# The V sums of two token tiles taken from whole 128-row blocks of the V table, loaded by SyncE three in flight

## The diff under test

The V sums are made in three ways. Tiles 0 and 1 keep the V gathers of before. For tiles 2 and 3 (`DENSE`) a full 128 x 16384 weight matrix is built in SBUF: for each token VectorE makes two 128x128 one-hot matrices (the expert's index above and below its lowest 7 bits; the first carries the weights), TensorE multiplies them to 128x128 weights, ScalarE copies those out; then each of the 128 blocks of 128 rows of V is loaded once by SyncE into a ring slot, and TensorE multiplies it with the weights of both tiles, in four PSUM banks. For the last tile V is gathered per pick of all tokens and VectorE sums it (`item`). The ring's order is one list, at most three block loads are under way, and the weight matrix lies over the projections' weights, so all of it comes behind the mixer. `ENDS` goes from (24, 66, 132, 195, 257) to (24, 60, 117, 171, 224); residuals of tiles 1 to 3 are stored to HBM and loaded back; one query block fewer stays in SBUF (`Q_KEPT` 6 to 5).

```diff
-ENDS = (24, 66, 132, 195, 257)
+ENDS = (24, 60, 117, 171, 224)
+FRONT = ENDS[-1]
+V0_FROM, V0_END = 24, 134
+V1_FROM, V1_FRONT = 140, 64
...
+def late_steps():
+    out = [("weights", WEIGHED_LATE), ("prep", 0), ("weigh", WEIGHED_LATE)]
+    number, q = FRONT, PICKS + V1_FRONT
+    for k in range(QUADS // 2):
+        out += [("unit", number), ("quad", 2 * k), ("add", q), ("unit", number + 1), ("quad", 2 * k + 1), ("add", q + 1)]
+        number, q = number + 2, q + 2
+    out += [("unit", number), ("unit", number + 1), ("prep", 1)]
+    number += 2
+    for k in range(QUADS // 2, QUADS):
+        out += [("unit", number), ("quad", 2 * k), ("add", q), ("quad", 2 * k + 1), ("add", q + 1)]
+        number, q = number + 1, q + 2
...
+    out += [("squares", 1), ("init", 0)]
+    gathers = []
+    for n in range(number, UNITS * TILES):
+        gathers += [("unit", n), None]
+    gathers += [("gelu_last", 0), ("gated_last", 0), ("finish", 1)]
+    gathers += [("item", p) for p in range(PICKS)]
+    blocks, ahead = 0, len(gathers) - 8
+    for i, one in enumerate(gathers):
+        if one:
+            out.append(one)
+        while blocks < KEYS - LAST_BLOCKS and (blocks + 1) * ahead <= (i + 1) * KEYS:
+            out.append(("block", blocks))
...
# SyncE
+            for n in range(KEYS):
+                place = PLACE["d", n]
+                kind, of = RING[place - SLOTS]
+                if kind == "u":
+                    sp.wait_ge(dot_ok, of + 1)
...
+                if n >= WB:
+                    sp.wait_ge(d_done, n - WB + 1)
+                sp.dma_start(row_slot[place % SLOTS], a["v"][KEYS * n:KEYS * n + KEYS, :]
+                             ).then_inc(wblk_in[(ring_base(TILES) + n) % WB], 16)
...
# TensorE
+            def dense_quad(c):
...
+                for i in range(4):
+                    n = 4 * c + i
+                    pe.wait_ge(oh_ok, n + 1)
+                    mm(bank[:, i, :], one_hot[:, n % OH, 1, :], one_hot[:, n % OH, 0, :], start=True, stop=True
+                       ).then_inc(mm_dense, 1)
...
+            def add_block(n, j):
+                place, at = PLACE["d", n], ring_base(TILES) + n
+                pe.wait_ge(wblk_in[at % WB], 16 * (at // WB + 1))
+                for half in range(2):
+                    last = mm(F[2 * j + half][:, :], dense[j][:, n, :], row_slot[place % SLOTS][:, 512 * half:512 * half + 512],
+                              start=False, stop=(n == KEYS - 1), skip_group_check=True)
+                return last
...
# VectorE
+            def dense_quad(c):
...
+                    v.tensor_scalar(one_hot[:, n % OH, 0, :], iota, picks_t[j][:, 1, tok:tok + 1],
+                                    picks_t[j][:, 0, tok:tok + 1], ALU.is_equal, ALU.mult)
+                    v.tensor_scalar(one_hot[:, n % OH, 1, :], iota, picks_t[j][:, 2, tok:tok + 1], None, ALU.is_equal
+                                    ).then_inc(oh_ok, 1)
...
+            def item(p):
...
+                v.scalar_tensor_tensor(acc[:, :], row_slot[place % SLOTS], dots[:, SAMPLE, p:p + 1],
+                                       acc[:, :] if p else hbuf[:, :], ALU.mult, ALU.add).then_inc(dot_ok, 1)
```

More of the change, by code:

```diff
@@ L42 @@
 NGROUPS = TILES * PICKS // GROUP
+PAIR_TILES = 2
+DENSE = (2, 3)
+Y_ORDER = (0, 1, 4, 2, 3)
+EIDX_OF = (0, 1, 0, 1, 2)
 PAIRED = (0, 2)
@@ L46 @@
 SLOTS = 14
-Q_KEPT = 6
+Q_KEPT = 5
 HELD = min(SLOTS, HP - Q_KEPT)
@@ L50 @@
 G_AT = 4
-LAG = 16
 SCALE = float(QD) ** -0.5
@@ L81 @@
 WEIGHED_AT = {0: {("project", 17): 0},
[L82 to L86, removed]
+              1: {("attend", 4): 1, ("gates", 1): 2},
+              2: {("query", 3): 3, ("project", 19): 4},
+              3: {("w_o", 1): 5},
+              4: {("w_o", 0): 6}}
+WEIGHED_LATE = 7
 def ring_first(t):
@@ L112, in steps_of @@
     for step, i, share in stages_of(t):
+        g = WEIGHED_AT[t].get((step, i))
+        if g is not None:
+            out.append(("weights", g, 0))
         out.append((step, i, share))
-        if (step, i) in WEIGHED_AT.get(t, {}):
-            out.append(("weigh", WEIGHED_AT[t][(step, i)], 1))
+        if g is not None:
+            out.append(("weigh", g, 1))
     return out
@@ L187, in group_at, with sets_before @@
     return g - 1 if at == 0 and 1 <= g <= NGROUPS else None
[L190 to L203, removed]
+def sets_before(number):
+    if number <= V0_END:
+        return max(0, round(PICKS * (number - V0_FROM) / (V0_END - V0_FROM)))
+    return PICKS + max(0, round(V1_FRONT * (number - V1_FROM) / (FRONT - V1_FROM)))
@@ new lines, in sets_at @@
+def sets_at(number):
+    return range(sets_before(number), sets_before(number + 1))
+def late_steps():
[9 more added lines that the diff above has]
+        number, q = number + 1, q + 2
+    assert q == V_SETS
+    out += [("squares", 1), ("init", 0)]
[10 more added lines that the diff above has]
+            out.append(("block", blocks))
+            blocks += 1
+        if blocks == KEYS - LAST_BLOCKS and (KEYS - 1) * ahead <= (i + 1) * KEYS:
+            out.append(("blocks", 0))
+            blocks = KEYS
+    return out
@@ new lines, in ring @@
+def ring():
+    out = []
+    for number in range(FRONT):
+        sets = [("v", q) for q in sets_at(number)]
+        if sets and sets[0] == ("v", PICKS):
+            out.append(("h", 1))
+        out += [("u", DOTS * number)] + sets[:1] + [("u", DOTS * number + 1)] + sets[1:]
+    for step, i in late_steps():
+        if step == "unit":
+            out += [("u", DOTS * i), ("u", DOTS * i + 1)]
+        elif step == "add":
+            out.append(("v", i))
+        elif step == "init":
+            out += [("h", 2), ("h", 3)]
+        elif step == "block":
+            out.append(("d", i))
+        elif step == "blocks":
+            out += [("d", n) for n in range(KEYS - LAST_BLOCKS, KEYS)]
+        elif step == "item":
+            out.append(("x", i))
+    return out
@@ L206, in row_count @@
+RING = ring()
+PLACE = {entry: place for place, entry in enumerate(RING)}
 def row_count(place):
-    return 16 * (place // SLOTS + (2 if place % SLOTS < HELD else 1))
-def rows_at(number):
-    return range(DOTS * (number - V_AFTER), DOTS * (number - V_AFTER) + DOTS) if number >= V_AFTER else ()
+    before = sum(RING[at][0] != "d" for at in range(place % SLOTS, place + 1, SLOTS))
+    return 16 * (before + (place % SLOTS < HELD))
 def chunks(t):
@@ L228, in chunk_of @@
     return chunks(t)[len(chunks(t)) - PARTS + part]
+TURNED_CHUNKS = sum(len(chunks(t)) for t in range(PAIR_TILES))
 def log_decay():
@@ L285, in build, with room @@
         WB = 3
-        wblk = sb("wblk", [P, WB, D_MODEL])
         PJ, MIX, R = 0, 3072, 4096
[L288 to L295, removed]
+        WORK = R + 6016
+        sizes = (KD * D_MODEL, Q_KEPT * D_MODEL, WORK, 2 * HEADS * QD, HEADS // 2 * RANK, 2 * HEADS * HD, HP * KEYS, 2560,
+                 WB * D_MODEL, TILES * HD // 2, TILES * HD // 2, RANK, P)
+        arena = sb("arena", [P, sum(sizes)])
+        begins = [sum(sizes[:i]) for i in range(len(sizes))]
+        def room(i, k=1):
+            flat = arena[:, begins[i]:begins[i] + sizes[i]]
+            return flat if k == 1 else flat.rearrange("p (k n) -> p k n", k=k)
+        w_o_all, w_q_kept, work = room(0, KD), room(1, Q_KEPT), room(2)
+        w_uq, w_ukt, w_uv, subk = room(3, 2), room(4, HEADS // 2), room(5, 2), room(6, HP)
+        wblk, cos64, sin64, gap = room(8, WB), room(9, TILES), room(10, TILES), room(12)
+        WEIGHTS = KEYS * P
+        dense = [arena[:, WEIGHTS * j:WEIGHTS * j + WEIGHTS].rearrange("p (i n) -> p i n", i=KEYS) for j in range(2)]
+        picks_t = [arena[:, 2 * WEIGHTS + 384 * j:2 * WEIGHTS + 384 * j + 384].rearrange("p (c n) -> p c n", c=3)
+                   for j in range(2)]
+        oh_at = 2 * WEIGHTS + 768
+        assert oh_at + OH * 2 * KEYS <= begins[12]
+        one_hot = arena[:, oh_at:oh_at + OH * 2 * KEYS].rearrange("p (s c n) -> p s c n", s=OH, c=2)
+        iota = gap
         cos32, sin32 = (ap[:, :, 0:HD // 2:2] for ap in (cos64, sin64))
@@ L319, in build @@
         hbuf = sb("hbuf", [P, D_MODEL])
[L320 to L325, removed]
+        eidx = sb("eidx", [P, 3, PICKS], U32)
+        gate = sb("gate", [P, TILES, PICKS])
+        pair_idx = sb("pair_idx", [P, PAIR_TILES, PICKS], U32)
+        dots = sb("dots", [P, TILES, PICKS])
         wgt = sb("wgt", [P, SHARE, GROUP])
@@ L643, in _ @@
                     sp.dma_start(wblk[:, n % WB, :], a["w_q"][hp]).then_inc(wblk_in[n % WB], 16)
+                    if 1 <= t < SAMPLE and hp == ring_first(t) + WB:
+                        sp.wait_ge(h_ok, 2 * t + 2)
+                        sp.dma_start(h_d[t - 1], hbuf[:, :]).then_inc(h_saved, 16)
                     if t == SAMPLE - 1 and hp == 6:
@@ L716, in gather_v, with gather_x @@
                     pool.wait_ge(idx_ok, SHARE * (n // PART_PICKS + 1))
[L717 to L726, removed]
+                wait_slot(place)
```

(196 more changed lines are left out.)

234 lines of the change are left out of this document (151 added, 83 removed).

## The computation

```python
def one_block(xb):
    q = (xb @ w_q).reshape(blk, PEER_HEADS, 2, PEER_DK // 2)
    s = jnp.einsum('thpd,hpnd->thpn', q, sub_keys)
    ...                                   # top 16 of 128 keys twice, top 16 of their sums
    expert = jnp.take_along_axis(cand_idx, best_j, axis=-1)
    g = jax.nn.softmax(best_s.astype(jnp.float32), axis=-1).astype(xb.dtype)
    u = jnp.take(u_tab, expert, axis=0)   # u_tab, v_tab: 16384 x 1024
    a = jax.nn.gelu(jnp.einsum('td,thkd->thk', xb, u), approximate=False) * g
    v = jnp.take(v_tab, expert, axis=0)
    return jnp.einsum('thk,thkd->td', a, v)
...
h = h + peer_ffn(rms_norm(h, ln2_w), ...)
y_prompt = rms_norm(hp, lnf_w)            # and y_sample likewise
```

## Baseline

| | |
|---|---|
| median of 3 runs | 1959.09 us (1958.73 to 1962.38) |
| the profiled execution, its span | 1959.1 us |
| moved by DMA | 765.32 MB, mean 391 GB/s |
| busy: TensorE, VectorE, GpSimd, ScalarE | 1551.5, 1240.8, 1230.6, 271.9 us |
| mean granted TensorE clock | 0.847 of full speed |
| 20 to 120 us of the span | TensorE busy 97.3 of 100 us, granted clock 1.00 |

### One profiled run, no edit

The page is one execution under the profiler, slowest core; times in us unless marked ns, Lnnn a source line. Parts: engine busy times, 40 slices in busy tenths (PEclk is TensorE's granted clock), DMA queues, the critical chain, the costliest instruction groups (busy, mean ns, idle before and its releaser), DMA issues.

```text
span 1959.1 us, 18953 instructions
## 1 busy us (share of the span) xinstructions
PE 1551.5 (79%) x6535; PEld 620.6 (32%) x6535; DVE 1240.8 (63%) x3197; ACT 271.9 (14%) x650; POOL 1230.6 (63%) x1302
## 2 busy tenths in 40 slices
PE   7997869977789868896878767778997766666677
PEld 4573435632243622242343512124454000000010
DVE  1489876599765776367744788975458954544420
ACT  2321212101131011011211001021111000000000
POOL 0125575666777665567776676774676777677773
PEclk9999889987899989898988977887898676666679
DMA  8869999999999999999999999999899999999998
GB/s 308 290 237 396 364 409 409 386 409 391 410 409 410 409 405 410 410 377 410 409 387 409 409 409 409 402 398 392 338 409 409 409 409 409 410 410 409 409 409 320
DMA packets 219744, 765.32 MB, mean 391 GB/s; under 512 B 26592, under 2 KB 34336, under 8 KB 218624
## 3 DMA queue, kind: packets, MB, share of 16 engines
q0 software_dynamic: 186608, 686.24, 88.4%
q1 hardware_dynamic: 30640, 74.94, 10.2%
q10 hardware_dynamic: 2400, 2.92, 0.4%
HBM read 756.81 MB, written 7.19 MB: 390 GB/s over the span
## 4 chain that ended last, share of the span: by engine, by line
PE 30%; DMA 29%; DVE 21%; POOL 13%; issue 6%; ACT 2%; SPq 0%; DVEq 0%; POOLq 0%; ACTq 0%
DMA rows<-in_v,pair_idx 22%; PE acc L1088 9%; DVE rows L1822 8%; POOL rows L718 7%; POOL rows L708 6%; DMA rows<-in_u,eidx 5%; PE F L765 4%; PE F L1017 3%; PE F L979 3%; PE F L940 2%; DVE work L1701 1%; DVE work L1709 1%; PE F L895 1%; DVE work L1703 1%; DVE work L1761 1%
## 5 line engine op out<-in xcount | busy, mean ns | idle before, releaser
L1088 PE MATMUL acc<-rows,spread_w 128*32 128x512 f32 x2560 | 778.3, 742 | 305.1 <-DMA rows<-in_v,pair_idx 304.3
L1822 DVE CUSTOM_DVE_ANT_0 rows<-rows,xps 128x1024 f32<-128x1024 f32 x640 | 763.2, 1218 | 398.2 <-DMA rows<-in_u,eidx 396.0
L708 POOL DMA_INDIRECT rows<-in_u,eidx x640 | 606.7, 948 | 330.3 <-issue 159.3
L718 POOL DMA_INDIRECT rows<-in_v,pair_idx x640 | 612.6, 957 | 295.5 <-issue 155.5
L1088 PEld LDWEIGHTS acc<-rows,spread_w 128*32 128x32 f32 x2560 | 112.6, 119 | 860.7 <-DMA rows<-in_v,pair_idx 705.5
L1017 PE MATMUL F<-work,wblk 128*128 128x128 f32 x640 | 81.7, 284 | 13.5 <-DMA wblk<-in_w_q 11.4
L1017 PEld LDWEIGHTS F<-work,wblk 128*128 128x128 f32 x640 | 76.2, 197 | 30.1 <-issue 16.5
L765 PE MATMUL F<-wblk,work 128*128 128x512 f32 (+1 forms) x192 | 81.8, 574 | 2.7 <-ACT work L1216 2.7
L979 PE MATMUL F<-w_o_all,work 128*128 128x512 f32 x160 | 76.2, 625 | 4.5 <-ACT work L1325 2.5
L765 PE MATMUL F<-wblk,keys_all 128*128 128x512 f32 (+1 forms) x96 | 48.4, 589 | 15.7 <-ACT work L1216 14.2
L1017 PEld LDWEIGHTS F<-work,w_q_kept 128*128 128x128 f32 x480 | 56.9, 198 | 10.9 <-issue 10.1
(11 more groups left out here) (276 smaller groups left out, 1435.6 us busy)
## 6 DMA issues: line engine op xcount, KB each, us to landing
wblk<-in_w_in SPq DMA_DIRECT2D x40, 512.0 KB, 6.8
wblk<-in_w_q SPq DMA_DIRECT2D x40, 512.0 KB, 7.8
rows<-in_u,eidx POOLq DMA_INDIRECT x640, 11.2
rows<-in_v,pair_idx POOLq DMA_INDIRECT x640, 11.4
rows<-in_w_in POOLq DMA_DIRECT2D x4, 2048.0 KB, 12.7
rows<-in_w_q POOLq DMA_DIRECT2D x10, 512.0 KB, 13.6
w_o_all<-in_w_o SPq DMA_DIRECT2D x8, 512.0 KB, 7.6
w_q_kept<-in_w_q SPq DMA_DIRECT2D x6, 512.0 KB, 12.7
```

The lines of the kernel that those rows point to most:

```text
L708: nc.gpsimd.indirect_dma_start(row_slot[u_place(n) % SLOTS], None, a["u"], bass.IndirectOffsetOnAxis(eidx[:, t % 2, pick:pick + 1], 0)).th ...
L718: nc.gpsimd.indirect_dma_start(row_slot[v_place(n) % SLOTS], None, a["v"], bass.IndirectOffsetOnAxis(pair_idx[:, t % 2, item:item + 1], 0) ...
L1088: last = mm(acc[lo:lo + ROPE, 512 * c:512 * c + 512], spread_w[:, g % 2, at:at + ROPE], row_slot[v_place(q) % SLOTS][:, 512 * c:512 * c + ...
L1822: v.tensor_tensor_reduce(row_slot[at % SLOTS], row_slot[at % SLOTS], xps[:, :], 1.0, 0.0, ALU.mult, ALU.add, dots[:, g % 2, k:k + 1]).then ...
```

## Forecast, written ahead of the run

The prediction took the transfers to bound the kernel: 1800 us with full transfers, plus 45 us for the blocks, 20 us for the one-hot matrices and 10 us for the mixer, made 1875 us, between 1815 and 1950.

## Timing with the edit

The edit cost 3.8% of the run time.

The changed kernel takes 2034.03 us (median of 4 runs, 2027.67 to 2036.95) against 1960.74 us for the kernel before on the same chip: a ratio of 1.0378, 95% interval 1.0355 to 1.0401. It is slower by 73 us. The profiled execution spans 2025.9 us.

What follows compares the result with a forecast made beforehand.

Steps and rivals of the forecast that it cites:

- The bytes: Whole kernel: 62 MB less moved, 159 us at the mean 391 GB/s, giving 1800 us if transfers stay full throughout.
- The mixer: Mixer: VectorE goes from about 68% to over 80% busy, transfers no longer hide the chain of steps everywhere: 10 us more.
- The blocks: Block stage: TensorE needs about 490 us for 128 blocks, the stage's loads 441 us: 45 us more.
- The one-hot matrices: Before the blocks: 512 one-hot instructions beside 100 dots on VectorE, some 230 us against 208 us of loads: 20 us more.
- The last tile's sums: Block stage: VectorE's 128 sums of the last tile, some 165 us, lie beside TensorE's blocks and cost nothing.
- The way to the other side: Block stage: loads landing after 11.4 us, three in flight, make it 650 us, about 2035 us in all; slower: 0.10.

## Review

### Why the prediction was wrong

The forecast was 1875 us, between 1815 and 1950, with a chance of 0.10 for a slower kernel; 2034 us came.

The main cause is the mixer. The change takes 338 expert gathers out of it, 173 MB (609 to 436 MB), and the bytes left would need 1124 us at the 388 GB/s of before; it took 1310 us, because the steps of the mixer, in program order with the dots and sums among them, now take longer than its transfers do. Those 186 us alone are more than the 159 us that the saved bytes were to bring. Three cuts show it. With the mixer's gathers cut to 1/32 of their bytes the kernel still takes 1988 us, and the mixer, with the DMA engines busy for 28% of it, still 1275 us. With its dots cut to a quarter of their columns the changed kernel takes 1941 us, 93 us less, while the same cut in the kernel before, whose transfers are full, brings 4 us. With dots, sums and gathers all made small it takes 1819 us, and the mixer ends at 1099 us.

Point by point:

- *The bytes.* 62 MB less were forecast, 61.8 were measured, and full transfers would have brought about 1800 us as the sum said: 1124 us of the mixer, 221 us of the one-hot matrices, 447 us of the blocks and 10 us at the end are 1802 us. With the 186, 22 and 16 us by which the three stages exceed their transfers this is 2026 us, the profiled execution.
- *The mixer, the step that failed.* The prediction saw that fewer expert units would stand among the same steps, that VectorE would go from 68% to over 80% busy, and that the chain of steps could then no longer be hidden everywhere; for this it added 10 us. The mechanism was right and its size was not: the term measured 186 us (171 us if the first 200 us, which have few gathers, are left as they are). VectorE's work was seen rightly: its 973 us would have been 86% of a mixer of 1134 us; they were 74% because the mixer took 1310. The error was to read the room from an engine's busy share, without a row, when what counts is the length of the chain that goes through VectorE, TensorE and the ring's slots by turns. Nothing shown of the kernel before gave that length, since its transfers covered it. It is 1275 us where the gathers' bytes are nearly gone, and that had to be set beside the transfers' 1124 us. Narrow dots shortened the mixer by 90 us, narrow dots and sums by 120 us, and all three made small by 216 us.
- *The blocks.* 490 us of TensorE were forecast for eight passes of 0.48 us for each of 128 blocks, and TensorE's clock held up. TensorE took 450 us, 0.44 us a pass, at a granted clock of 1.00; the stage took 463 us, 16 over the transfers' 447 where 45 was forecast (the forecast's own 490 less 441 us is 49, a slip that changes nothing).
- *The one-hot matrices, from which the weight matrix is built.* VectorE was forecast as the limit there with 230 us, 20 over the transfers; it took 243 us, 22 over, VectorE busy for 239. An instruction took at most (239 - 122 us of dots) / 512 = 0.23 us, the stage's few other instructions included; it was taken as 0.2 without a row.
- *The last tile's sums.* VectorE's 128 sums were to cost nothing beside the blocks: they took 164 us there, and TensorE was busy all but 11 of 463 us. This held.
- *The way to the other side.* A landing of 11.4 us with three blocks in flight was priced at 2035 us, and 2034 us came; this is chance. Blocks landed in 6.5 us, the stage took 463 us and not 650, and TensorE waited 10 us in it for blocks. A variant with six block loads in flight has no measured time, so that this rests on the trace alone. A total that fits a story isn't the story: the stretch where the time goes has to fit too.

The Trainium skill, Perfetto Trace Analysis, section Identifying the Most-Contended Engine, would have the most contended engine optimized first, and goes by occupancy for VectorE, by HBM utilization for DMA, and for TensorE by its FLOPs or the busy share of its weight loads, not by its busy time with matmuls. In this mixer VectorE stood at 74%, TensorE's weight loads at 42% (544 of 1310 us), and the transfers at 333 GB/s, 81% of the 410 GB/s that gathers reached alone in the kernel before; by that rule, with the share taken against these 410 GB/s, the transfers come first. The runs do not agree with it: nearly all of the gathers' bytes taken away brought 46 us, three quarters of the dots' columns 93 us. The Trainium skill, Perfetto Trace Analysis, section Optimization Strategy, says that regimes with different limits may gain from being interleaved. The trace agrees on the regimes: VectorE at 98% in the one-hots and TensorE at 98% in the blocks follow a mixer where TensorE (76%, by matmul busy time) and VectorE (74%) both have room. No run here shows what interleaving them would bring.

What stays open: how much of the 1099 us is the steps' own chain, how much the dots and sums that were left, and how much the ring's order. In that run, with gathers of 128 bytes a row, TensorE's granted clock was 0.83, and it still waited 81 us for V gathers and VectorE 73 us for U gathers, which GpSimd issues in one order and only when a slot is free; a different order of the ring wasn't tried, and neither was another share of units for each tile (`ENDS`). Whether loading the blocks from GpSimd would differ wasn't tried either; the blocks' stage, at 452 of 463 us of TensorE, leaves little for it.

### What to carry to other kernels

Before transfers are taken out of a stage that they bound, find the length of what they hide: run the stage with its transfers made small and all other work whole, and compare that time with the transfers' new time. Here they were 1275 and 1124 us, and together they took 1310: the longer of the two sets the least that the stage can take, and the time of full transfers alone was no forecast for it. And check a total against its stages before a cause is believed, even where it fits to the microsecond.

### What the runs showed of the hardware

Block loads issued by SyncE ran beside GpSimd's gathers at 385 GB/s together; in that stage the blocks landed in 6.6 us and the gathers in 7.0 to 7.1 us (medians). TensorE, with full 128-column weights and 452 of 463 us busy, kept a granted clock of 1.00 (2.4 GHz) there; it was 0.84 on the mean in the mixer, where TensorE was busy for 990 of 1310 us. V sums of 512 columns in two different groups of 32 columns ran side by side: with one of each pair dropped, for 192 pairs, the sums' busy time fell only from 219 to 196 us and TensorE's by 14 us.
